# Six filling products behind a turning, and one weight tile's parts moved ahead, at the start of an MLP

## Time and profile before

| what | value |
|---|---|
| timed, median of 3 runs | 768.42 us (768.14 to 768.77) |
| the profiled execution | 763.7 us, longest span 762.1 us |
| spans of the cores 0 to 7 | 762.1, 759.9, 761.1, 761.1, 761.9, 759.3, 761.0, 761.4 us |
| TensorE, core 0 | busy 731.5 us, 96% of the span |
| granted TensorE clock, core 0, by 1 us from 661 to 667 | 1.00, 0.52, 0.50, 0.50, 0.77, 1.00 |
| granted TensorE clock from 661 to 666 us, cores 0 to 7 | 0.66, 1.00, 1.00, 0.78, 1.00, 1.00, 1.00, 1.00 |
| all waits of TensorE from 655 us to the end, core 4 | 1.6 us for `hmT_lo`, 1.2 us for `w_lo`, 0.2 us for `mixed` |
| the twelve products ahead of the first turning | 2.91 us |
| high part of a tile (ScalarE), mean | 1.05 us |

### The profile page before, as it was taken

The page is one execution under the profiler, slowest core; times in us unless marked ns, Lnnn a source line. Parts: engine busy times, 40 slices in busy tenths (PEclk is TensorE's granted clock), DMA queues, the critical chain, the costliest instruction groups (busy, mean ns, idle before and its releaser), DMA issues.

```text
span 762.1 us, 10058 instructions; the slowest of 8 cores (759.3 to 762.1 us)
## 1 busy us (share of the span) xinstructions
PE 731.5 (96%) x3716; PEld 602.6 (79%) x3716; DVE 618.5 (81%) x804; ACT 418.5 (55%) x602; POOL 195.4 (26%) x271
## 2 busy tenths in 40 slices
PE   7999999999999999999999998999899999899996
PEld 6998878788787888878878765887677777678885
DVE  4647988879799797997878977887888778799986
ACT  5644265544535235343253464875676766687973
POOL 1000303308144181451703676300211120000000
PEclk9999999999999999999999999999999999999999
DMA  7914221221212221233122156829324327989990
GB/s 222 255 68 137 83 70 42 70 97 56 81 50 59 101 77 61 77 111 104 58 81 77 56 163 196 256 83 264 131 88 161 121 73 216 308 252 339 328 322 29
DMA packets 29728, 103.35 MB, mean 136 GB/s; under 512 B 4080, under 2 KB 4592, under 8 KB 29552
## 3 DMA queue, kind: packets, MB, share of 16 engines
q1 hardware_dynamic: 28512, 99.56, 40.4%
q0 software_dynamic: 1024, 3.15, 1.6%
q10 hardware_dynamic: 144, 0.00, 0.0%
HBM read 101.12 MB, written 1.57 MB: 135 GB/s over the span
## 4 chain that ended last, share of the span: by engine, by line
PE 74%; DVE 14%; ACT 4%; POOL 3%; issue 3%; DMA 2%; DVEq 0%; ACTq 0%; POOLq 0%
PE proj L217 11%; PE proj L216 11%; PE proj L218 11%; DVE w_lo L206 4%; PE tail_acc L216 3%; PE tail_acc L217 3%; PE tail_acc L218 3%; POOL x_weighted L593 3%; PE turned L1046 2%; PE ps_state L1127 2%; DVE soft_top L1481 2%; PE wide_bank L216 2%; DVE kT_lo L1468 2%; PE turned L1108 2%; PE wide_bank L218 2%
## 5 line engine op out<-in xcount | busy, mean ns | idle before, releaser
L206 DVE TENSOR_TENSOR w_lo<-w_raw,w_hi 128x1024 fp32r<-128x1024 f32 (+1 forms) x117 | 147.5, 1294 | 54.4 <-ACT w_hi L201 53.8
L216 PE MATMUL proj<-hT,w_hi 128*128 128x512 f32 x384 | 156.8, 408 | 0.0
L217 PE MATMUL proj<-hT,w_hi 128*128 128x512 f32 x384 | 151.6, 395 | 0.0
L218 PE MATMUL proj<-hT,w_lo 128*128 128x512 f32 x384 | 151.1, 393 | 0.0
L201 ACT ACTIVATE w_hi<-w_raw 128x1024 fp32r<-128x1024 f32 (+1 forms) x117 | 117.6, 1040 | 56.5 <-PE proj L218 42.4
L788 DVE SCALAR_TENSOR_TENSOR conv_sum<-conv_in,vec,conv_sum 128x1024 f32<-128x1024 f32 x96 | 128.9, 1343 | 3.4
L216 PEld LDWEIGHTS proj<-hT,w_hi 128*128 128x128 f32 x384 | 72.2, 188 | 17.6 <-issue 1.7
L217 PEld LDWEIGHTS proj<-hT,w_hi 128*128 128x128 f32 x384 | 72.3, 188 | 17.2 <-issue 1.7
L218 PEld LDWEIGHTS proj<-hT,w_lo 128*128 128x128 f32 x384 | 72.2, 188 | 16.7
L576 POOL TENSOR_TENSOR conv_in<-conv_in,vec 128x14 f32<-128x14 f32 x48 | 12.2, 254 | 267.3 <-ACT conv_in L683 267.3
L737 ACT ACTIVATE conv_sum<-conv_sum 128x1024 f32<-128x1024 f32 x24 | 25.5, 1062 | 73.1 <-DVE conv_sum L788 73.0
(11 more groups left out here) (384 smaller groups left out, 1729.1 us busy)
## 6 DMA issues: line engine op xcount, KB each, us to landing
w_raw<-in_stream SPq DMA_DIRECT2D x120, 512.0 KB, 4.9
w_raw_ahead<-in_stream SPq DMA_DIRECT2D x49, 512.0 KB, 9.5
n_x<-in_x SPq DMA_DIRECT2D x8, 512.0 KB, 8.4
group_rows<-in_rows POOLq DMA_DIRECT2D x8, 256.0 KB, 4.5
w_raw<-in_stream SPq DMA_DIRECT2D x4, 352.0 KB, 7.3
scratch_y<-y_off POOLq DMA_DIRECT2D x8, 128.0 KB, 3.8
probs<-scratch_y SPq DMA_DIRECT2D x1, 1024.0 KB, 8.6
tail_post_row<-in_rows SPq DMA_DIRECT2D x2, 512.0 KB, 14.7
```

Source lines behind the costliest of these rows:

```text
L206: self.nc.vector.tensor_tensor(self.lo_of(n)[:, cs], self.raw_of(n)[:, cs], self.hi_of(n)[:, cs].bitcast(F32), ALU.subtract).then_inc(self ...
L216: pe.matmul(out, a[0], b[0], start=start, stop=False)
L217: pe.matmul(out, a[0], b[1], start=False, stop=False)
L218: return pe.matmul(out, a[1], b[0], start=False, stop=stop)
```

```diff
@@ block.scalar
-                w.split_hi(act, n)
+                if n != after_tile(T_FF - 1) + 1:
+                    w.split_hi(act, n)
...
                     act.wait_ge(x1_done, 2)
                     square(1, 1, x)
+                    w.split_hi(act, n + 1)
                     split(HM, (1,))
                     rooting(1)
@@ block.vector
-                w.split_lo(dve, n)
+                if n != after_tile(T_FF - 1) + 1:
+                    w.split_lo(dve, n)
...
                         nc.vector.tensor_tensor(mixed[:, cs], x[:, cs], pre_row[:, cs], ALU.mult).then_inc(hm_done, 1)
+                    w.split_lo(dve, n + 1)
                     split(HM, (1,))
                     mean(1)
                     inverse(1)
@@ block.tensor
-            for _ in range(12):
-                pe.matmul(acc[1][:, 0:HALF], attT[0][:, 0, :], attT[0][:, 0:HK, :], start=True, stop=True)
+            keep_busy(pe, acc[1][:, 0:HALF], attT[0][:, 0, :], attT[0][:, 0:HK, :], 12)
             turn(HM, mixed, hm_done, (1, 2), (0,))
+            keep_busy(pe, acc[1][:, 0:HALF], attT[0][:, 0, :], attT[0][:, 0:HK, :], 6)
```

## The result

The kernel after takes 766.85 us (median of 12 runs), the kernel before 768.81 us in the same set of 12 runs each: a ratio of 0.9976, 95% interval 0.9965 to 0.9987. By the ratio that is 1.8 us less, 1.0 to 2.7 us by the interval; the two medians lie 2.0 us apart. Executions that ran 25 us and more longer, with the clock of one die lowered over much of the kernel (here one of the twelve of the kernel after, 826.94 us), are left out of every ratio, interval and mean span in this document.

A forecast was written before the change was run, and what follows sets the result against it. TensorE hardly waits in the tail, so it sets the time. Core 0 wins about 2.4 us, core 4 about 1.3 us; the slowest core's span falls 1.5 us, giving 766.8 us, range 766.0 to 767.7.

The forecast's parts named there:

- the two parts fit into idle time: Next tile's high part (1.05 us) and low part (1.23 us) fit before the second half's split, ending by about 664.4.
- the way to a slower time: Moved parts, 2.27 us in sequence, push back the second half's parts and root: near 769.3 us, chance of slower 0.04.
- 1.2 to 1.4 us from this wait: Fourth product's 1.23 us wait on core 4 for a weight's low part goes: 1.2 to 1.4 us on every core.
- the tile after it would be ready just in time: The tile after the moved one is ready about 668.2, just as the fourth product would end.
- time won there reaches the end: In the MLP tail each later product follows its predecessor, so time won arrives almost whole, before a fixed-length end chain.
- six fillers delay nothing and hold the clock: Behind the turning at 659.11, six fillers (1.46 us) fill 1.57 us of TensorE idle, delay nothing and should hold the clock.
- The fillers' share: Held clock in the first MLP tiles: about 1.1 us more on a core like core 0, which would win about 2.4 us.
- its own 1.5 us: Forecast gain on the slowest core: core 4's span becomes the longest, at 760.6 against 762.1 us.

The follow-up runs named there:

- the single parts: Two kernels against the kernel before: fourth tile's parts moved ahead without fillers, 763.45 us, ratio 0.9981; six fillers without the move, 763.94 us, ratio 0.9995.

## Why the prediction was right, and where luck came in

The main cause: the fourth weight tile of the MLP is now split while ScalarE and VectorE wait for the turning of the second half of the activations, and TensorE's wait for that tile's low part (1.23 us on a core whose clock stayed up, 0.74 us on core 0, where it fell) is gone on every core. With that move alone, and no filler, the kernel took 763.45 against 764.54 us, ratio 0.9981 (0.9972 to 0.9991); the whole change measured 0.9977 beside it and 0.9976 at first. By these middle values some three quarters of the gain or more are this wait (0.19 of 0.23% in the time, 1.33 of 1.80 us in the mean span of all cores). Whether the whole gain is above 0.2% is not settled: it is 0.13 to 0.35% by the first interval.

Point by point:

- **That the two parts fit into idle time** held. They were forecast to end before VectorE has the second half's parts to make. In the trace after, VectorE still stands idle 0.66 us between the moved low part and its part of the second half, and ScalarE begins its own part of it 0.64 us behind the second turning in either kernel; so the way to a slower time, in which the moved 2.27 us push the second half back, did not come about.
- **1.2 to 1.4 us from this wait** held on the cores whose clock stayed up. From the output projection's last product to the second MLP block such a core took 18.64 us before and 17.25 us after: 1.39 us. It is more than the 1.23 us of the wait because a wait is counted from the end of the product ahead, while products in a row begin before that end: begin to begin, the fourth tile's first product came 1.62 us behind its predecessor on core 4 before (666.66 to 668.28) and comes 0.22 us behind it on core 0 after (668.37 to 668.59), 1.40 us less. On cores whose clock fell it can't be read as closely: one such core took 18.69 us with the moved parts alone, five such cores 19.74 to 20.27 us before, so 1.05 to 1.6 us.
- **That the tile after it would be ready just in time** held: the fifth tile's product begins at 670.76 us on core 4, 0.27 us behind the begin of its predecessor, where products in a row have 0.23 us.
- **That time won there reaches the end** held: from the second block's first product to the end of the span it is 86.6 us before (core 4, 675.31 to 761.9) and 86.5 us in the profile of the kernel after that was taken with the single parts (core 5, 674.32 to 760.8).
- **That six fillers delay nothing and hold the clock** held. The first product begins 2.23 us behind the turning in either kernel. Without fillers the granted clock fell to 0.50, the 1.2 GHz level, in the first tiles of the MLP on 6 of 24 profiled cores (two and three of eight in the two profiles of the kernel before, one of eight with the moved parts alone); with them on none of 24. The Trainium skill's page "TensorE: Matmul & The Clock Gate", section "Part 1: The HAM clock gate", says that the clock is set by how busy the engine has been lately, and that the same kernel has more or fewer products at the low clock from run to run. The traces agree: behind the same 1.57 us of idle the clock fell on only some cores.
- **The fillers' share was sized from one execution, and that the sum fits is in part luck.** The forecast gave them about 0.2 us (1.5 on the slowest core less 1.3 for the wait), by taking the cores of one execution in the order in which that one left them: the slowest, whose clock fell, wins 2.4 us, and another whose clock held wins 1.3 us and is then last. But the fall moves: it met cores 0 and 3 in the first profile of the kernel before, and 1, 4 and 5 in a second one, where it thus met the two slowest cores (4 and 5 with 762.9 and 763.1 us). The same reckoning on this second profile, with each core's stretch brought to 17.25 us, would leave the last core at 760.6 us: an estimate of 2.5 us in place of 1.5. The measured 1.8 us lies between, and its interval, 1.0 to 2.7 us, holds both. Nor do the runs size the fillers closely: the mean span of all cores fell by 0.23 us with fillers alone and by 0.47 us when they came on top of the moved parts, either with a standard error of 0.2 to 0.3 us, and the time with fillers alone, ratio 0.9995 (0.9986 to 1.0003), can't tell 0.2 from 0.5 us.
- **The level was taken from the timed runs and the cores from a profile that was not like them.** The page before came from an execution of 763.7 us, while the timed runs of the same kernel took 768 us. The forecast carried a difference from one to the other without asking why they are 4.7 us apart. It did no harm, because the difference is the same at both levels within the intervals: 768.81 to 766.85 us in the first set of runs, 764.54 to 762.73 us in the second, which was taken together with the single parts. That the forecast of 766.8 us (its own 1.5 us taken from 768.42 us make 766.9) met the measured 766.85 us to 0.05 us is luck: the three runs that it started from had 768.42 us, the twelve beside the kernel after 768.81 us, and the measured gain was larger by about as much.

## What to carry to other kernels

Where an engine that feeds TensorE does its work in program order, look for the place where that engine itself stands idle behind TensorE and put the next operand's preparation there: here it delayed nothing and took away the whole wait behind it, and the rows of the three engines around that place were enough to size it. Filling products keep the clock only on the cores and in the runs in which it would have fallen; value them by how often the last core is such a core, and by more than one profile. Before a difference is read from whole spans, compare the granted clock of all cores; a stretch between two landmarks near the change was steady to 0.05 us on the cores whose clock held, where the spans of the cores differ by 4 us.

## What the runs showed that was not expected

The kernels ran at two levels, 4.2 us apart, whatever the kernel: 768.81 and 766.85 us in the first set of runs, 764.54 and 762.73 us in the second. The profile after, from the first set, shows granted clocks of 0.81, between the two levels of 1.2 and 2.4 GHz, on all four cores of a die at the same time: on cores 0 to 3 from about 680 to 694 us, on cores 4 to 7 from about 675 to 682 or 686 us and around 704 us and 728 us, and on both dies around 496 us. TensorE had hardly paused before those of the MLP (waits of 0.2 us each). The view by windows, core 0 and then core 4:

```profile
core 0: us, PE busy (x) PEld busy (x) DVE busy (x) ACT busy (x) POOL busy (x), PEclk, DMA share, GB/s
680.00:684.00 4.00, 4.00 (x21) 3.44 (x20) 3.98 (x5) 2.69 (x4) 0.00 (x0) 0.81 1.01 289
684.00:688.00 4.00, 4.00 (x17) 3.34 (x16) 3.84 (x4) 2.97 (x4) 0.00 (x0) 0.81 1.00 343
...
676.00:680.00 4.00, 4.00 (x17) 3.33 (x16) 3.51 (x4) 3.14 (x4) 0.00 (x0) 0.81 1.01 256
680.00:684.00 4.00, 4.00 (x21) 3.41 (x21) 3.78 (x4) 2.08 (x3) 0.00 (x0) 0.81 1.01 300
```

They are no doing of the change: the same kernel in the second set has 0.997 to 0.999 on the cores of its profile. From the first product of the MLP's second block to the end a core takes 86.4 to 86.8 us there and 88.5 to 89.4 us in the profile from the first set, so 2 to 3 us of the difference in level lie in this part. That the kernel before met them in the first set's timed runs is likely, its level being as much higher (4.3 us, against 4.1 us for the kernel after), but its clocks there are not on record, so this is argued and not shown; nor do the results say why the two sets differ. The second set ran on one chip, and whether the first ran on the same one is not on record.

The Trainium skill, in the section "Part 1: The HAM clock gate" of "TensorE: Matmul & The Clock Gate", tells of a peak-current limiter that takes a whole die to 13/16 of the clock, 81.2%, once three of its cores run dense products, and holds it while the load lasts. The number and the four cores at once agree with the trace after. Two things differ, and there the measurement decides: in that trace the stretches at 0.81 ended after about 5 to 16 us while TensorE went on without a pause, and the second set, with eight cores at the same products and a mean clock of 0.995 or more on each core of all four profiles, shows that such a load need not set it off.
